# Finer places for the experts of a mixture: units of 32 tokens, 32 steps in place of 34

## The edit

The capacities are now multiples of 32, with remainders of 96, 64 and 32 rows. A remainder of 96 is computed as three quarters of a step with the same expert, beside one expert of 32 (kind T); an odd remainder of 64 as two quarters beside two of 32 (kind M). The steps are 4 + 28 = 32, where they were 4 + 30 = 34, and each stands where the new `ORDER` puts it. The loads are one for each expert as before, three transfers of 1 MB each. The functions of the engines are unchanged.

```diff
-CAPS = (256, 192, 192) + (P,) * 8 + (HALF,) * 18 + (QUART,) * 32
+CAPS = ((224,) * 1 + (160,) * 1 + (128,) * 4 + (96,) * 7 + (64,) * 15 + (32,) * 33)
...
-ORDER = "NQWWQNNWQWNWWNQWNWQNQWWWNNWQWQ"
+ORDER = "NNNMWQNWTQTNNWTQQTTTTWNTQWWQ"
...
-    steps = [[Part(shared, 0)], [Part(shared, P)], [Part(fixed[0], 0), Part(shared, T - HALF)],
-             [Part(fixed[1], 0), Part(fixed[2], 0)]]
+    steps = [[Part(shared, 0)], [Part(shared, P)], [Part(fixed[0], 0), Part(shared, T - HALF)]]
+    steps += [[Part(fixed[i], 0), Part(fixed[i + 1], 0)] for i in range(1, FIXED, 2)]
+    rest = {n: [Part(at[p], CAPS[p] - n) for p in range(POS) if CAPS[p] % P == n] for n in (3 * QUART, HALF, QUART)}
+    single = rest[QUART]
+
+    def quarters(part, n):
+        return [Part(part.load, part.first + QUART * i) for i in range(n)]
+
     wide = [[Part(at[p], f)] for p in range(POS) for f in range(0, CAPS[p] - P + 1, P)]
-    rest = [Part(at[p], CAPS[p] - HALF) for p in range(POS) if CAPS[p] > QUART and CAPS[p] % P]
-    kinds = {"W": wide, "N": [rest[i:i + 2] for i in range(2, len(rest), 2)],
-             "Q": [[Part(at[p + i], 0) for i in range(4)] for p in range(POS - CAPS.count(QUART), POS, 4)]}
-    i = CAPS.count(256) * 2 + CAPS.count(192)
-    wide.insert(i, rest[0:2])
-    while any(kinds.values()):
-        for k in ORDER:
-            if kinds[k]:
-                steps.append(kinds[k].pop(0))
+    three = [quarters(h, 3) + [single.pop(0)] for h in rest[3 * QUART]]
+    pairs = [rest[HALF][i:i + 2] for i in range(0, len(rest[HALF]) - 1, 2)]
+    mixed = [quarters(h, 2) + [single.pop(0), single.pop(0)] for h in rest[HALF][2 * len(pairs):]]
+    kinds = {"W": wide, "T": three, "N": pairs, "M": mixed, "Q": [single[i:i + 4] for i in range(0, len(single), 4)]}
+    for k in ORDER:
+        steps.append(kinds[k].pop(0))
+    assert not any(kinds.values())
```

## The computation

```python
gates = jnp.zeros((t, N_EXPERTS), jnp.float32).at[rows, idx].set(wts)   # 8 experts of each token

def expert_step(acc, ew):
    wg, wu, wd, g = ew                       # (1024, 256), (1024, 256), (256, 1024), (t,)
    hid = jax.nn.silu(x @ wg) * (x @ wu)
    return acc + (g[:, None] * (hid @ wd)).astype(acc.dtype), None

routed, _ = lax.scan(expert_step, jnp.zeros_like(x), (w_gate, w_up, w_down, gates.T))
shared = (jax.nn.silu(x @ ws_gate) * (x @ ws_up)) @ ws_down
```

## Baseline

| | before |
|---|---|
| time, median of 3 executions | 762.77 us (760.83 to 764.11) |
| span of the profiled execution | 761.7 us |
| TensorE busy | 673.9 us, 88% |
| VectorE busy | 303.0 us, 40% |
| ScalarE busy | 147.3 us, 19% |
| moved by DMA | 261.80 MB, mean 344 GB/s |
| share of the 16 DMA engines, q1 (weights among others) | 81.4% |
| HBM read, written | 264.47 MB, 4.12 MB |

### Its profile

One profiled execution on the slowest core, in us unless ns is written; L12 is line 12 of the kernel. 1 busy time (PEld: TensorE's weight loads), 2 busy tenths in 40 slices (PEclk: granted clock), 3 DMA queues, 4 the chain that ended last, 5 costly groups with the idle time before them and its releaser, 6 DMA issues.

```text
span 761.7 us, 10481 instructions
## 1 busy us (share of the span) xinstructions
PE 673.9 (88%) x3687; PEld 381.4 (50%) x3687; DVE 303.0 (40%) x856; ACT 147.3 (19%) x240; POOL 76.0 (10%) x111
## 2 busy tenths in 40 slices
PE   4689997697999999999599999999749999998852
PEld 3357775475744545544345544544324564554342
DVE  2429946124543334453223432433222334332253
ACT  3131113103411221211111221221111122122102
POOL 4000311901010010010000100100000010000000
PEclk9889999699799999999899999999989999999976
DMA  8999553944459999999999999999999999999602
GB/s 275 407 410 388 214 221 134 395 158 175 171 206 398 370 420 419 419 420 418 421 410 421 417 393 411 420 418 419 420 419 420 419 421 412 385 403 422 215 1 62
DMA packets 48396, 261.80 MB, mean 344 GB/s; under 512 B 6840, under 2 KB 10544, under 8 KB 23368
## 3 DMA queue, kind: packets, MB, share of 16 engines
q1 hardware_dynamic: 41954, 249.87, 81.4%
q0 software_dynamic: 5904, 10.68, 3.8%
q10 hardware_dynamic: 485, 0.57, 0.3%
HBM read 264.47 MB, written 4.12 MB: 353 GB/s over the span
## 4 chain that ended last, share of the span: by engine, by line
PE 73%; DMA 17%; DVE 3%; SPq 3%; ACT 1%; issue 1%; POOL 1%; DVEq 0%; ACTq 0%
PE gu_ps L1586 28%; DMA gu_w<-in_w_up 12%; PE y_ps L1627 12%; DMA w_in_sb<-in_w_in 5%; PE bank L1562 5%; PE bank L1563 4%; PE y_ps L1434 3%; PE gu_ps L1434 3%; PE gu_ps L1551 3%; PE bank L1434 3%; PE bank L1376 2%; PE gu_ps L1376 2%; PE y_ps L1376 2%; PE gu_ps L1682 1%; PE bank L1409 1%
## 5 line engine op out<-in xcount | busy, mean ns | idle before, releaser
L1586 PE MATMUL gu_ps<-gu_w,xg 128*32 128x512 f32 (+2 forms) x1072 | 234.1, 621 | 26.2 <-DMA gu_w<-in_w_up 26.2
L1586 PEld LDWEIGHTS gu_ps<-gu_w,xg 128*32 128x32 f32 (+2 forms) x1072 | 81.2, 138 | 175.6 <-issue 175.6
L1627 PE MATMUL y_ps<-d_w,hidT 128*32 128x512 f32 (+2 forms) x560 | 124.4, 598 | 0.7 <-ACT hidT L769 0.7
L1109 DVE TENSOR_TENSOR hidg<-silg,gu_ps 128x256 f32<-128x256 f32 x34 | 21.1, 619 | 191.8 <-ACT silg L767 191.8
L1562 PE MATMUL bank<-scat,y_lo 128*128 128x288 f32 x272 | 86.2, 336 | 2.6 <-DVE y_lo L1192 2.6
L647 POOL DMA_INDIRECT x_rows<-h_rows,slot_i x32 | 34.9, 1092 | 448.2 <-DVE slot_v L1176 448.2
L1563 PE MATMUL bank<-scat,y_hi 128*128 128x288 f32 x272 | 75.8, 294 | 0.0
L1277 DVE TENSOR_TENSOR acc<-bank,acc 128x288 f32<-128x288 f32 x128 | 58.5, 457 | 37.3 <-PE bank L1563 32.8
L1192 DVE SCALAR_TENSOR_TENSOR y_lo<-y_ps,slot_v,y_hi 128x1024 fp32r<-128x1024 f32 x32 | 41.1, 1284 | 75.7 <-ACT y_hi L778 75.7
L1627 PEld LDWEIGHTS y_ps<-d_w,hidT 128*32 128x32 f32 (+2 forms) x560 | 40.4, 135 | 56.7 <-issue 55.3
L778 ACT ACTIVATE y_hi<-y_ps,slot_v 128x1024 fp32r<-128x1024 f32 x32 | 35.6, 1114 | 140.6 <-PE y_ps L1627 140.6
(11 more groups left out here) (330 smaller groups left out, 585.0 us busy)
## 6 DMA issues: line engine op xcount, KB each, us to landing
gu_w<-in_w_gate SPq DMA_DIRECT2D x64, 1024.0 KB, 13.8
gu_w<-in_w_up SPq DMA_DIRECT2D x64, 1024.0 KB, 19.5
d_w<-in_w_down SPq DMA_DIRECT2D x64, 1024.0 KB, 20.3
ada<-in_w_ada SPq DMA_DIRECT2D x6, 4096.0 KB, 20.4
w_in_sb<-in_w_in SPq DMA_DIRECT2D x1, 4608.0 KB, 30.1
w_out_sb<-in_w_out SPq DMA_DIRECT2D x1, 4096.0 KB, 15.0
w_in_sb<-in_w_in SPq DMA_DIRECT2D x1, 3072.0 KB, 37.7
x_keep<-xT SPq DMA_DIRECT2D x1, 1152.0 KB, 6.0
```

What stands on the lines that cost most here:

```text
L1586: ins = nc.tensor.matmul(gu_ps[rows_of_part[t], 0, :], tokens_of(step, t, k), gu_w[part.slot][:, :, k, :], start=(k == 0), stop=(k == C - 1))
L1627: ins = nc.tensor.matmul(y_ps[rows_of_part[t], cols], hidT[:, f, rows_of_part[t]], d_w[part.slot][:, f, cols], start=(f == 0), stop=(f == ...
```

## Timing with the edit

Run time went up by 8.1%.

| | before | after |
|---|---|---|
| time, median of 4 executions each | 762.57 us (760.83 to 764.11) | 824.24 us (823.61 to 824.86) |
| ratio, 95% interval | | 1.0812 (1.0792 to 1.0832) |
| span of the profiled execution | 761.7 us | 822.1 us |
| TensorE busy | 673.9 us | 673.1 us |
| q10 (transfers that ScalarE issues), moved | 0.57 MB | 3.72 MB |

A forecast was written before the change was run, and what follows sets the result against it. The prediction took weight loads at about 420 GB/s and TensorE as nearly level, with the loads limiting the gain. 762.8 less about 6 of regained stream, less 1 of the tail, plus 2 of new stops gave 758 us, range 751 to 766.

The forecast's parts named there:

- the new capacities hold this input's counts: Steps' places: third cut from 192 to 128, five from 128 to 96; the 758 us sum includes no overflow loop.
- strongest way to the slower side: Behind the steps: smaller places no longer hold this input's counts, so the overflow loop runs, 785 us; slower side's chance 0.15.
- The price of the overflow: Loop behind the steps: a load of 3 MB and a product that nothing covers, each some 25 us.
- two steps fewer mostly turn into waits for weights: From third step to last: 28.7 us of TensorE work goes, but 203.20 MB at 420 GB/s still take 484 us.
- some 6 us come back: Weight stream: time lost to full buffers, some 6 us, is what can be won, as fewer steps free buffers sooner.
- in the last step the gate and up product shrinks from 8.67 to 7 us: At the end: TensorE kept busy may shorten this product, but down weights land after it anyway; 1 us off the tail.
- the narrow place of the order: The 224 and 160 experts hold two of six buffers before a four-load step; queue stops 2 to 6 us, 2 summed.

## Looking back

### Why the prediction was wrong

The prediction said 758 us, by a sum of what the shorter list of steps wins. The kernel took 824.24. **The main cause is one token.** The most loaded experts of this input have 220, 155 and 129 tokens, and the new capacities give the third 128 rows where the old gave 192. The loop behind the steps, which did not run before, now runs: it costs 67.8 us (824.24 with it, 756.48 with the loop taken out and this one token left out of the sum), and with the third place at 160 rows and the sixth at 96, all tokens computed, the kernel took 758.49 us.

Point by point:

- **That the new capacities hold this input's counts: wrong, and this is the step that failed.** The prediction named the overflow as its strongest way to the slower side and gave the slower side 0.15, but took it for the unlikely case without anything to bear that out. No profile shows a count of tokens. Only the input does, and the margins of the new capacities on it are small: 224 for 220, 160 for 155, 128 for 129.
- **The price of the overflow, put at 25 us: mis-sized by a factor of 2.7.** It was taken as one load of 3 MB and one product. The working turn alone costs 36.0 us (792.43 with the loop bounded at one turn, less 756.48 without it). It is a chain in which only the load is covered: TensorE gathers the rows by 48 matmuls in 9.33 us while the weights arrive and waits for them only 0.6 us more, until 735.34. It computes gate and up in 9.21 us, and then each engine waits for the one before it, down to eight scatters and additions. The other 31.8 us (824.24 less 792.43) are the 54 turns that have nothing to do. The loop's bound is 55, and by the code TensorE, VectorE and ScalarE each step through all of them. With one turn forced on the old capacities and the 34 steps, the kernel took 830.95 us, 68.4 more, so the price belongs to the loop and not to the new steps. The bound stood in the code, 288 x 8 / 64 + 3 + 16 = 55, and was not multiplied by anything.
- **That two steps fewer mostly turn into waits for weights, since the bytes stay the same: right.** TensorE's waits for the gate and up weights went from 26.2 to 47.8 us, 21.6 of the 28.7 us that two steps of 14.34 had taken. From 225 to 700 us the weights and the rest flow at 417 GB/s where they flowed at 413. The Trainium skill, Perfetto Trace Analysis, in the section Roofline, says that a lone core is held by its 16 DMA engines at about 435 GB/s in all; the traces agree with it, with no slice of 13 to 15 us above 425 GB/s.
- **That some 6 us come back, because fewer steps free the weight buffers sooner: right in size and direction, on a sum that was off.** The last step began at 699.01 and not 704.57, and without the loop the kernel took 756.48 us, 6.1 less than before. The waits of the load queue for TensorE to be done with a buffer fell from 241.9 to 175.0 us (from 225 us on). But the prediction read what the stream had lost too low. In slices of 13.4 us, those in which the DMA of the kernel before moved less than 420 GB/s lack 286 GB/s when they are added up, which is 9.1 us of a stream at 420; the prediction had about 190 and 6 us. From 225 to about 685 us the stream lacked 8.1 us before and 3.7 after, so 4.4 came back there. Another 1.5 us were won ahead of 225 us, where the kernel after had already moved 0.64 MB more of weights.
- **That in the last step the gate and up product shrinks from 8.67 to 7 us, but is hidden by the down weights behind it, of which the sum took 1 us: half right.** It took 7.11 us. The down product began at 709.54, 7.1 us earlier than before, so the down weights hid none of it. The last scatters gave 1.3 us of this back (from the first scatter behind the last down product to the start of the last addition 6.7 us, 5.4 before): TensorE's granted clock was 0.76 from 715 to 722 us, and 1.00 over the same work before.
- **That the narrow place of the order costs 2 us: too high, as far as the trace tells.** The place is where the second parts of the two largest experts are computed together; its gate and up product starts at 377.84 us. The slice of the DMA from 374 to 389 us ran at 396 GB/s where its neighbours have 419 and 421, which is some 0.9 us of lost stream (25 of 420, times 14.9 us). No run changed this place alone.

So the 61.7 us between the two kernels (824.24 less 762.57) split, by the medians, into 6.1 us less for the steps, 36.0 more for the turn that works and 31.8 more for those that don't.

### What to carry to other kernels

A capacity that is cut closer to the data is a bet on the data: before any sum of instructions, count what the input puts in each place, and set the smallest margin beside the price of a miss. Price the fallback whole, with every turn of its loop and not only with those that work; here one token over cost eleven times what two steps fewer gave. And where weight loads set the pace, steps taken away from TensorE return as waits, and only what the stream had lost comes back.

### What the runs showed of the hardware

An empty turn is not free. 54 of them took 28.8 us on VectorE, 0.53 us each, in the kernel after and in the old plan with a forced turn alike, with no instruction that does work. The chain there is VectorE's sequencer at the loop and its condition, with a piece of "issue" every 0.27 us, two in a turn. The Trainium skill, Advanced Engine Details and Errata, in the section Control Flow Timing, gives about 108 ns for a compare-and-branch and 51 ns for a branch that is always taken. An estimate from this page for a turn with two compares and one branch back is 0.27 us; the trace shows 0.53, and it decides.

TensorE was later still: behind the 55 turns it began the mean square 3.46 us after its input was ready, and 0.04 us after it with a loop of one turn. No data or code was being loaded meanwhile (0 GB/s from 787 to 797 us). That each of its turns is longer than VectorE's would explain it, but the trace does not show its turns, so this is not shown. While all engines stood in the empty turns, TensorE's granted clock was 0.50, the lower of its two levels (1.2 GHz), after 0.73 on average in the working turn.
